# Splits of w_up's units one place earlier in ScalarE's and VectorE's order, and the pooled half of the mix moved ahead of the third block of values

### Which function is being tuned?

```python
h = rmsnorm(x, g_mix_pre)
u, q, k, v = split(h @ w_in)
y_pool = rmsnorm(pool_mixer(u, w_pool, pool_scale), g_pool_out)
y_attn = rmsnorm(moba_attention(q, k, v, rel_bias), g_attn_out)
mix = concat([y_pool, y_attn]) @ w_out
x = x + rmsnorm(mix, g_mix_post)
h = rmsnorm(x, g_mlp_pre)
ff = square(relu(h @ w_up)) @ w_down
x = x + rmsnorm(ff, g_mlp_post)
```

### What does the change do?

On ScalarE, `up_hi` of units 14 to 18 moves up: 14 stands ahead of `values(0)`, 15 takes 14's two places around `exponentials(0)`, 16 takes 15's place, 17 surrounds the two `probs_turned`, and 18 surrounds the copy of the pooled mix. Units 19 and later keep their place. On VectorE, the first half of `up_lo(17)` moves ahead of `normalize(2)` and the second half ahead of `normalize(3)`; `up_lo(19)`, which was two halves on either side of the gained attention output (`yT_attn`), becomes one instruction ahead of it. On TensorE, the pooled half of the mix moves ahead of all of `values(2)` instead of standing between its two halves.

```diff
--- before.py
+++ after.py
@@ -543,29 +543,31 @@
             up_hi(13, 1, 2)
             act.wait_ge(own_in, 32)
             square(0, x_own[:], junk[:, 0:HALF], 1 / D ** 0.5)
+            up_hi(14)
             values(0)
-            up_hi(14, 0, 1)
+            up_hi(15, 0, 1)
             act.wait_ge(squared, 1)
             exponentials(0)
-            up_hi(14, 1, 2)
+            up_hi(15, 1, 2)
             exponentials(1)
             act.wait_ge(y_pool_scaled, 1)
             nc.scalar.activation(y_sq, y_chan, ACT.Square, scale=1 / HALF ** 0.5).then_inc(pool_squared, 1)
-            up_hi(15)
+            up_hi(16)
             values(1)
+            up_hi(17, 0, 1)
             probs_turned(0)
             probs_turned(1)
-            up_hi(16)
+            up_hi(17, 1, 2)
             exponentials(2)
             exponentials(3)
-            up_hi(17)
+            up_hi(18, 0, 1)
 
             act.wait_ge(mix_pool_mm, 1)
             act.wait_ge(r_ready, M_POOL + 1)
             nc.scalar.activation(mixp[:], mix_pool_bank[:], ACT.Copy, scale=r_row[:, M_POOL:M_POOL + 1]).then_inc(
                 mix_pool_ready, 1)
+            up_hi(18, 1, 2)
             values(2)
-            up_hi(18)
             probs_turned(2)
             probs_turned(3)
             up_hi(19, 0, 1)
@@ -733,21 +735,21 @@
             maxima(2)
             maxima(3)
             up_lo(16)
+            up_lo(17, 0, 1)
             normalize(2)
+            up_lo(17, 1, 2)
             normalize(3)
-            up_lo(17)
             dve.wait_ge(r_ready, M_OWN + 1)
             nc.vector.tensor_scalar(s_own, r_row[:, M_OWN:M_OWN + 1], 1.0, None, ALU.min).then_inc(s_ready, 1)
             dve.wait_ge(s_ready, 1)
             nc.vector.reciprocal(s_inv, s_own).then_inc(s_ready, 1)
             nc.vector.tensor_scalar(x_own_s[:], x_own[:], s_own, None, ALU.mult).then_inc(own_scaled, 1)
             up_lo(18)
-            up_lo(19, 0, 1)
+            up_lo(19)
             dve.wait_ge(pv_mm, 1)
             dve.wait_ge(pool_squared, 1)
             nc.vector.tensor_tensor(yT[:, NG:, :], by_channel(pv_bank[:, 0:HALF // 2]), gain_of(G_ATTN),
                                     ALU.mult).then_inc(yT_attn, 1)
-            up_lo(19, 1, 2)
             mean_square(M_ATTN, EPS)
             up_lo(20, 0, 1)
             up_lo(20, 1, 2)
@@ -971,14 +973,13 @@
             token_sums(M_POOL)
             turn_probs(0)
             turn_probs(1)
-            values(2, range(0, 4))
 
             pe.wait_ge(yT_pool, 1)
             pe.wait_ge(mean_ready, M_POOL + 1)
             for c in range(NG):
                 ins = mix_chunk(mix_pool_bank, c)
             ins.then_inc(mix_pool_mm, 1)
-            values(2, range(4, KC))
+            values(2)
             turn_probs(2)
             turn_probs(3)
             values(3, range(0, 4))
```

### Where does the old version spend its time?

One profiled execution on the slowest core, in us unless ns is written; L12 is line 12 of the kernel. 1 busy time (PEld: TensorE's weight loads), 2 busy tenths in 40 slices (PEclk: granted clock), 3 DMA queues, 4 the chain that ended last, 5 costly groups with the idle time before them and its releaser, 6 DMA issues.

```text
span 163.2 us, 2237 instructions; the slowest of 8 cores (162.0 to 163.2 us)
## 1 busy us (share of the span) xinstructions
PE 147.8 (91%) x885; PEld 68.6 (42%) x885; DVE 74.3 (46%) x100; ACT 72.4 (44%) x96; POOL 17.6 (11%) x44
## 2 busy tenths in 40 slices
PE   6999999999999999999998989999999999766640
PEld 2289344344446444633554655555334333121110
DVE  0027999889042877869456764931202000000021
ACT  3396989855468465494929494050023000000010
POOL 6247000030300010100001204200000000000010
PEclk9999999999999999999999999999999999999996
DMA  3999999999999999999998999999999999999602
GB/s 124 253 303 321 345 342 349 347 301 333 306 297 279 399 328 309 318 349 337 346 331 321 317 289 311 317 327 353 313 359 325 357 353 341 323 355 302 228 0 64
DMA packets 8849, 49.70 MB, mean 305 GB/s; under 512 B 1042, under 2 KB 1699, under 8 KB 3848
## 3 DMA queue, kind: packets, MB, share of 16 engines
q1 hardware_dynamic: 8540, 49.02, 90.7%
q0 software_dynamic: 160, 0.40, 1.2%
q10 hardware_dynamic: 140, 0.15, 0.3%
HBM read 49.29 MB, written 0.27 MB: 304 GB/s over the span
## 4 chain that ended last, share of the span: by engine, by line
PE 49%; issue 36%; DMA 4%; ACT 3%; POOL 2%; DVE 2%; POOLq 0%; SPq 0%; DVEq 0%
PE bank L850 13%; PE bank L883 11%; DMA x_tok<-in_x_dram 4%; PE bank L937 4%; PE bank L866 4%; PE bank L816 2%; PE bank L891 2%; PE bank L860 2%; PE bank L823 2%; PE bank L1020 2%; POOL stat L435 2%; PE bank L827 1%; ACT split L482 1%; PE bank L892 1%; PE bank L921 1%
## 5 line engine op out<-in xcount | busy, mean ns | idle before, releaser
L642 DVE SCALAR_TENSOR_TENSOR split<-raw,stat,split 128x1024 f16<-128x1024 f32 (+1 forms) x12 | 21.6, 1816 | 5.2 <-ACT split L482 5.2
L1058 PE MATMUL bank<-split,hT 128*64 128x512 f32 x88 | 20.1, 597 | 3.9 <-DMA split<-in_w_down_dram 3.9
L850 PE MATMUL bank<-hT,split 128*128 128x512 f16 x96 | 22.0, 379 | 0.4 <-DVE split L633 0.4
L883 PE MATMUL bank<-split,hT 128*128 128x512 f16 x96 | 21.9, 379 | 0.0
L633 DVE SCALAR_TENSOR_TENSOR split<-raw,stat,split 128x1024 f16<-128x1024 f32 (+1 forms) x17 | 19.9, 1216 | 1.3 <-ACT split L472 1.3
L472 ACT ACTIVATE split<-raw,stat 128x1024 f16<-128x1024 f32 (+1 forms) x17 | 17.7, 1090 | 3.9 <-DMA raw<-in_w_in_dram 3.8
L482 ACT ACTIVATE split<-raw,stat 128x1024 f16<-128x1024 f32 (+1 forms) x14 | 19.1, 1385 | 0.0
L435 POOL TENSOR_TENSOR stat<-stat 128x1 f32<-128x1 f32 x6 | 6.3, 1056 | 108.9 <-DVE stat L666 108.9
L507 ACT ACTIVATE prob<-bank 128x512 f32<-128x512 f32 x1 | 0.6, 597 | 32.8 <-PE bank L1058 32.8
L797 DVE TENSOR_TENSOR mgg<-bank,rows 128x512 f32<-128x512 f32 x1 | 0.7, 692 | 30.8 <-ACT prob L507 30.8
L850 PEld LDWEIGHTS bank<-hT,split 128*128 128x128 f16 x96 | 9.2, 98 | 12.3 <-issue 1.8
(11 more groups left out here) (136 smaller groups left out, 165.4 us busy)
## 6 DMA issues: line engine op xcount, KB each, us to landing
raw<-in_w_up_dram SPq DMA_DIRECT2D x13, 1024.0 KB, 14.6
split<-in_w_down_dram SPq DMA_DIRECT2D x11, 1024.0 KB, 23.5
raw<-in_w_in_dram SPq DMA_DIRECT2D x8, 1024.0 KB, 13.1
split<-in_w_out_dram SPq DMA_DIRECT2D x4, 1024.0 KB, 19.0
raw<-in_w_down_dram SPq DMA_DIRECT2D x3, 1024.0 KB, 9.8
x_tok<-in_x_dram SPq DMA_DIRECT2D x4, 512.0 KB, 7.0
x_tok<-in_w_up_dram SPq DMA_DIRECT2D x2, 1024.0 KB, 12.1
split<-in_w_up_dram SPq DMA_DIRECT2D x1, 1024.0 KB, 13.8
```

Of the source, the lines that this page charges most:

```text
L642: nc.vector.scalar_tensor_tensor(out=to[:, 1, part], in0=raw_slot(u)[:, part], scalar=g_up_ws[:, c:c + 1], in1=to[:, 0, part], op0=ALU.mul ...
L850: ins = nc.tensor.matmul(score_bank(p)[:], in_chunk(S_K, w, c)[:, p * P:(p + 1) * P], hT[:, a, c, :], start=c == 0 and n == 0, stop=c == K ...
L883: ins = nc.tensor.matmul(v_bank(t)[:], hT[:, a, c, t * P:(t + 1) * P], in_chunk(S_V, w, c), start=c == 0 and n == 0, stop=c == KC - 1 and ...
L1058: ins = nc.tensor.matmul(ff_bank[h * TOK:(h + 1) * TOK, :], aT[:, c, :], direct(u)[0][:, place:place + HALF], start=c == 0, stop=u == UNIT ...
```

### How fast was the old version?

| | us |
|---|---|
| median of 3 runs | 165.72 |
| lowest, highest run | 164.88, 168.52 |
| the profiled execution's own time | 165.01 |
| its span on the slowest core | 163.2 |
| spans of the eight cores | 162.0 to 163.2 |
| TensorE busy | 147.8 (91%) |
| VectorE busy | 74.3 (46%) |
| ScalarE busy | 72.4 (44%) |
| loads from memory | 49.29 MB, 304 GB/s over the span |

### Faster or slower?

New time over old: 1.0245, so slower.

The changed kernel took 169.34 us (median of 6 runs, 168.86 to 171.17) against 165.44 us for the kernel before. The ratio is 1.0245, with a 95% interval of 1.0169 to 1.0321: slower, by about 4 us, though the interval leaves open whether by more than 2%. The profiled execution took 169.16 us, its span was 167.4 us, and the eight cores' spans were 164.5 to 167.4 us, with a mean granted clock of 0.970 to 0.984.

A forecast was written before the change was run, and what follows sets the result against it. The prediction took the stream of loads, not TensorE, to set the end. It summed 165.7 + 0.9 us for unit 24's late load = 166.6, less some 0.2 for smaller idle gaps: 166.4 us, range 164.9 to 168.4.

The forecast's parts named there:

- the late load of unit 24: VectorE's merged low split of unit 19 ends near 89.0 us; that load, issued at 88.08 before, costs the stream 0.9 us.
- the stream of loads sets the end: DMA engines full up to 88 us, almost full afterwards; TensorE waits 5.5 us for w_down near the end.
- the earlier splits and the moved half of the mix: Units 14 to 18 only deepen a full queue; the pooled half swaps with equally long work; both counted as zero.
- 0.2 us that the sum gave back for smaller idle gaps: Smaller idle gaps elsewhere may give back some 0.2 us, taking 166.6 to 166.4 us.
- the slip of TensorE's chain: Attention output starts near 89.0 instead of 86.41 us, so TensorE's mix and all that follows slip about 2.55 us.
- the 5.5 us of waiting at the end: TensorE's five waits for w_down near the end, 5.5 us in all, were to absorb the 2.55 us slip.
- such a fall of the clock: TensorE's idle gap, about 3 us, could add to the slower end if its clock falls; no size given.
- slow case: Slip delays splits of units 21 to 23, loads 29 to 31; queue runs dry: 169.1 us; over 2% slower: 0.14.
- the loads behind the chain still find the queue filled: Condition for absorbing the 2.55 us slip: loads of units 26 to 31, hanging on the slipped chain, find the queue filled.

### Why was the prediction wrong?

**The main cause.** The prediction gave 166.4 us; 169.34 us was measured. The merge of unit 19's low split into one instruction ahead of the gained attention output lengthened the kernel by about 4 us: with that edit alone the kernel took 170.06 us (ratio to the kernel before 1.0264, interval 1.0167 to 1.0360), and with that edit alone taken back from the changed kernel 165.45 us (1.0005, 0.9969 to 1.0040). Roughly 1 us of it is the late load of unit 24. The other 3 us come from the fall of TensorE's clock at the idle gap that the merge makes: with filler products in that gap the clock stayed at 1.00, the attention half of the mix started as late as in the changed kernel, and the time was 1.0055 of that before (1.0007 to 1.0103) instead of 1.0245.

**Right: what bounds the kernel.** The prediction held that the stream of loads sets the end. As a mean of the eight cores, TensorE waited 4.8 us for w_down before and still 3.5 us after the change, so the loads set the end both times.

**Right: the earlier splits and the moved half of the mix are worth nothing.** The changed kernel without the merge contains all of them and equals the kernel before within 0.4%. The 0.2 us that the sum gave back for smaller idle gaps had no figure behind it, and no run here could tell it from nothing.

**Right: the late load of unit 24.** The prediction charged 0.9 us, since the merged split waits for a high half that itself waits for TensorE, and the queue is nearly dry there. The load was issued 1.06 us later, and with the attention output moved ahead of the merged split, so that only this load was late, the kernel took 1.0062 of the time before (1.0022 to 1.0102), about 1.0 us.

**Wrong: the slip of TensorE's chain, which was mis-sized because the clock was left out.** The prediction put the slip at 2.55 us and held that the 5.5 us of waiting at the end would absorb it. The split alone did slip the chain by about that much: with filler products in the gap, which kept the clock up, the load of unit 29 was issued 2.34 us later than before. That kernel's time, 1.0055 of the time before, is by these ratios no longer than that of the kernel with the late load alone (1.0062), so a slip of this size is absorbed to within about 1 us, as wide as the two intervals leave it. But in the changed kernel the gap is idle. On its slowest core TensorE stood still for 3.14 us, the granted clock went to 0.50 (1.2 GHz), and the next twelve matmuls took 4.47 instead of 2.77 us. The load of unit 29 was then issued 4.58 us late (mean of the eight cores), 2.24 us of which is the clock. The prediction named such a fall of the clock in one clause as something that could add to its slow case; it left it out of the sum, and the sum needed it.

**Wrong with it: that the loads behind the chain still find the queue filled.** The prediction made the absorption hang on this. Units 29 to 31 are loaded into raw slots that come free by splits of units 21 to 23, and these stand on VectorE behind the slipped chain. A slip of 2.34 us still found loads in the queue (0.32 us of missing DMA work over 104 to 112 us, against 0.08 before); one of 4.58 us did not (1.45 us). The prediction described this dry queue as its slow case and gave 169.1 us for it. That this is so close to the measured 169.34 us is luck: it charges the whole 2.55 us slip and nothing for the clock, while the slip without the clock cost nothing that can be measured beyond the late load, and the clock cost about 3 us.

**What the sum leaves open.** The missing DMA work does not add up to the 4 us. Against the kernel before it grew by 1.0 us over 86 to 94 us and by 1.4 us over 104 to 112 us. Against the changed kernel with only the merge taken back, which took no longer than the kernel before, it grew by just 0.4 us (from 1.24 to 1.60) and 1.2 us (from 0.25 to 1.45), so a dry stretch in one profiled execution is no exact price. Another 1.2 us lies in a lower rate at a full DMA share over 112 to 140 us: 327 GB/s after the change against 343 before. It was 334 with the gap filled and 344 with the attention output first, so it goes along with the slipped chain; why the rate is lower was not tested.

On the clock, the Trainium skill, page "Perfetto Trace Analysis", section "Matmul Optimizations", says that the matmul engine scales power with utilization, so that matmuls should run back to back in batches. The runs agree: the same twelve matmuls behind the same late operand took 2.77 us with filler products ahead of them and, on the slowest core, 4.47 us without. Its page "TensorE: Matmul & The Clock Gate", section "What's actually happening", names 1.2 and 2.4 GHz as the two levels; the finest stretches here show 0.50 and 1.00, and a value such as 0.62 is a mean over a stretch in which the clock changed.

### What carries over to other kernels?

When two halves of a step are merged, see what the second half waits for: here it waited for the other engine, which waited for TensorE, and the merged step carried that wait onto the operand that TensorE needed next. Price an idle gap of TensorE, if the clock falls there, as the gap plus what the matmuls behind it cost at the lower clock, and look for work, even useless work, to put into it. Where loads hang on the slipped chain, slack at the end absorbs the slip only as long as these loads still find others queued ahead of them: a slip of 2.34 us did here, one of 4.58 us did not. So follow the slots that the late steps free.

### What was unexpected of the hardware?

- With 3.14 us of idleness on TensorE ahead of the attention half of the mix, the granted clock fell on all eight cores (means of 0.50 to 0.84 over 92 to 96 us in the changed kernel and in the one with the merge alone), while with 0.53 us of idleness in the same place it stayed at 1.00. The cores did not fall at the same point. In the changed kernel, core 4 already showed 0.58 over 88 to 89 us, inside its gap, and its first four matmuls of the mix took 1.98 instead of 1.08 us. Core 0, whose gap ended at 90.07 us, showed 1.00 until 91 us, and only its next twelve ran slowly.
- With a full DMA share the rate is not fixed: means of the eight cores over the same 28 us ran from 327 to 344 GB/s between these kernels.
